# Bulk transfers in the middle of an iteration, and another order of the last two iterations

## The edit

- The residual load xo of block o + 1 is issued late in iteration o + 2 rather than early in the next one; the load xt stands before the gates zz rather than among them.
- The store of the layer-1 output is issued before the eviction of v0 rather than after it; in layer 2 the statistics and the final scaling (yfin) of blocks 8 to 13 move forward in the iteration.
- The casts of the layer-2 weights are issued in iterations 0 to 4, behind GpSimd's copies of the states. The cast of w_out is issued in iteration 8, and its load waits for it with a semaphore of its own.
- In iteration 16, S5's output matmuls y, GELU and the store of g of block 15 stand ahead of the GLA scores. The final scaling of block 14 stands behind the last mix.
- In iteration 17 the output projection of block 15 takes the S5 part first and the head parts as they come; statistics and scaling go slice by slice. The residual of block 15 is taken from xt, which still holds it.
- The final S5 states (xfin) are computed behind the matrix states.

The plans of the PSUM rings, not shown, follow the same order. The diff, cut to its changed lines:

```diff
--- before.py
+++ after.py
...
                         ins.then_inc(P.full, 1)
+        def pe_out_last(o):
+            def part(kind, us):
+                t, hf = int(kind[3]), int(kind[4])
+                for u in us:
+                    ins = mm(P.bank(kind, o)[:, :], mixT[:, u, t * 128:(t + 1) * 128], wout[:, u, hf * 512:(hf + 1) * 512], u == 6, u == 5)
+                return ins
+            kinds = ("out00", "out01", "out10")
+            pe.wait_ge(sm["mix_c"], 2 * (o + 1))
+            for kind in kinds:
+                pe.wait_ge(*P.before(kind, o))
+                part(kind, (6, 7))
+            for j in range(2):
+                pe.wait_ge(*Q.emptied("o%d" % j, o))
+                for kind in kinds:
+                    part(kind, (j, j + 3))
+            pe.wait_ge(*Q.emptied("o2", o))
+            for kind in kinds:
+                part(kind, (2, 5)).then_inc(P.full, 1)
+            pe.wait_ge(*P.before("out11", o))
+            part("out11", (6, 7, 0, 3, 1, 4, 2, 5)).then_inc(P.full, 1)
...
-        def act_y(o):
+        def act_y1(o, t):
             dst = y0 if o < 8 else yp
             r = (o % 8) * 256
+            if o < 8:
+                act.wait_ge(*P.emptied("out%d1" % t, o))
+            else:
+                act.wait_ge(sm["y_fin"], 2 * (o - 8) + t + 1)
+            act.dma_start(out=dst[r + t * 128:r + (t + 1) * 128, :], in_=res(o)[:, t, :]).then_inc(sm["y_out%d" % t], 16)
+        def act_y(o):
             for t in range(2):
-                if o < 8:
-                    act.wait_ge(*P.emptied("out%d1" % t, o))
-                else:
-                    act.wait_ge(sm["y_fin"], 2 * (o - 8) + t + 1)
-                act.dma_start(out=dst[r + t * 128:r + (t + 1) * 128, :], in_=xo[:, t, :]).then_inc(sm["y_out%d" % t], 16)
+                act_y1(o, t)
...
             sp.wait_ge(*P.filled("out11", 7))
+            sp.wait_ge(sm["wocast"], 16 * 2)
             for j in range(4):
...
+            if k == 0:
+                pool.dma_start(out=wb_rb, in_=w_rb[1]).then_inc(sm["wcast"], 16)
             if k < 5:
...
             else:
-                pool.dma_start(out=wb_rb, in_=w_rb[1]).then_inc(sm["wcast"], 16)
-                pool.dma_start(out=wb_out[:, 0:4096], in_=w_out[1][:, 0:4, :].rearrange("p u c -> p (u c)")).then_inc(sm["wcast"], 16)
-                pool.dma_start(out=wb_out[:, 4096:8192], in_=w_out[1][:, 4:8, :].rearrange("p u c -> p (u c)")).then_inc(sm["wcast"], 16)
+                pool.dma_start(out=wb_out[:, 0:4096], in_=w_out[1][:, 0:4, :].rearrange("p u c -> p (u c)")).then_inc(sm["wocast"], 16)
+                pool.dma_start(out=wb_out[:, 4096:8192], in_=w_out[1][:, 4:8, :].rearrange("p u c -> p (u c)")).then_inc(sm["wocast"], 16)
...
             act.wait_ge(*P.filled("glu", o))
-            act.wait_ge(*Q.emptied("y", o))
+            act.wait_ge(*Q.emptied("y", o if o < NB - 2 else NB - 1))
             act.wait_ge(sm["zin"], min(o + 2, NB))
...
             act.activation(out=yst[:, 4:6], in_=yst[:, 2:4], func=AF.Exp, scale=-0.5).then_inc(sm["y_stat"], 1)
+        def act_ystat_last(t):
+            o, i = NB - 1, NB - 9
+            act.wait_ge(sm["mix_c"], 2 * (o + 1))
+            act.wait_ge(*P.emptied("out%d1" % t, o))
+            act.wait_ge(sm["y_fin"], 2 * i)
+            act.wait_ge(sm["y_sq"], 2 * i + t)
+            act.activation(out=ga[:, :].bitcast(BF16), in_=xt[:, t, :], func=AF.Square, accum_out=yst[:, t:t + 1]).then_inc(sm["y_sq"], 1)
+            act.wait_ge(sm["y_sq"], 2 * i + t + 1)
+            act.activation(out=yst[:, 2 + t:3 + t], in_=yst[:, t:t + 1], func=AF.Ln, scale=1.0 / D, bias=EPS).then_inc(sm["y_ln"], 1)
+            act.wait_ge(sm["y_ln"], i + 1 + t)
+            act.activation(out=yst[:, 4 + t:5 + t], in_=yst[:, 2 + t:3 + t], func=AF.Exp, scale=-0.5).then_inc(sm["y_stat"], 1)
...
+        def res(o):
+            return xo if o < NB - 1 else xt
         def dve_out(o, t, hf):
-            if hf == 0:
+            if hf == 0 and o < NB - 1:
                 dve.wait_ge(sm["xo_in%d" % t], 16 * (o + 1))
...
             hs = slice(hf * 512, (hf + 1) * 512)
+            r = res(o)
             dve.wait_ge(*P.filled(kind, o))
-            dve.tensor_tensor(out=xo[:, t, hs], in0=P.bank(kind, o)[:, :], in1=xo[:, t, hs], op=ALU.add).then_inc(P.done(kind, o), 1)
+            dve.tensor_tensor(out=r[:, t, hs], in0=P.bank(kind, o)[:, :], in1=r[:, t, hs], op=ALU.add).then_inc(P.done(kind, o), 1)
...
             dve.tensor_tensor(out=zca[:, 0, :], in0=zca[:, 1, :], in1=zca[:, 2, :], op=ALU.add).then_inc(cy, 1)
-            if a % 8 == 7:
-                l = a // 8
-                xf = sm["xfin"]
-                if l == 1:
-                    dve.wait_ge(sm["state_out"], 16 * 3)
-                for lo, hi in ((0, 64), (64, 0)):
-                    dve.tensor_tensor(out=zca[lo:lo + 64, 3, :], in0=zz[hi:hi + 64, :, 32], in1=ssw[hi:hi + 64, :, 0], op=ALU.mult
-                                      ).then_inc(xf, 1)
-                dve.tensor_tensor(out=zca[:, 4, :], in0=zz[:, :, 32], in1=rotC[:, :, 32], op=ALU.mult).then_inc(xf, 1)
-                dve.wait_ge(xf, 4 * l + 3)
-                dve.tensor_tensor(out=zca[:, 5, :], in0=zca[:, 3, :], in1=zca[:, 4, :], op=ALU.add).then_inc(xf, 1)
+        def dve_xfin(l):
+            xf = sm["xfin"]
+            if l == 1:
+                dve.wait_ge(sm["state_out"], 16 * 3)
+            for lo, hi in ((0, 64), (64, 0)):
+                dve.tensor_tensor(out=zca[lo:lo + 64, 3, :], in0=zz[hi:hi + 64, :, 32], in1=ssw[hi:hi + 64, :, 0], op=ALU.mult
+                                  ).then_inc(xf, 1)
+            dve.tensor_tensor(out=zca[:, 4, :], in0=zz[:, :, 32], in1=rotC[:, :, 32], op=ALU.mult).then_inc(xf, 1)
+            dve.wait_ge(xf, 4 * l + 3)
+            dve.tensor_tensor(out=zca[:, 5, :], in0=zca[:, 3, :], in1=zca[:, 4, :], op=ALU.add).then_inc(xf, 1)
...
-        def dve_yfin(o):
+        def dve_yfin1(o, t):
             i = o - 8
...
                 dve.wait_ge(sm["gfload"], 16)
-            dve.wait_ge(sm["y_stat"], i + 1)
+            dve.wait_ge(sm["y_stat"], i + 1 + (t if o == NB - 1 else 0))
+            dve.scalar_tensor_tensor(out=res(o)[:, t, :], in0=res(o)[:, t, :], scalar=yst[:, 4 + t:5 + t], in1=gfr[:, :], op0=ALU.mult,
+                                     op1=ALU.mult).then_inc(sm["y_fin"], 1)
+        def dve_yfin(o):
             for t in range(2):
-                dve.scalar_tensor_tensor(out=xo[:, t, :], in0=xo[:, t, :], scalar=yst[:, 4 + t:5 + t], in1=gfr[:, :], op0=ALU.mult,
-                                         op1=ALU.mult).then_inc(sm["y_fin"], 1)
+                dve_yfin1(o, t)
...
             if it == 7:
-                act.wait_ge(sm["wcast"], 16 * 13)
+                act.wait_ge(sm["wcast"], 16 * 11)
                 act_w("uc", "uc")
...
                 act_xo(0)
-            elif 0 < o < NB:
-                act_xo(o)
             if S6 is not None:
...
                     act_w("qa", "qa")
+            if a == NB - 1:
+                act_gelu(a)
+                act_gelu2(a)
             if ino:
...
                 act_sq(a, 1)
+            if o == NB - 1:
+                for t in range(2):
+                    act_ystat_last(t)
+                for t in range(2):
+                    act_y1(o, t)
+            elif 8 <= o < NB - 2:
+                act_ystat(o)
+            elif 0 <= o < 8:
+                act_y(o)
             if inb:
...
                 act_sq(a, 2)
-            if ino and o >= 8:
-                act_ystat(o)
-            elif ino:
+            if 8 <= o < NB - 2:
                 act_y(o)
...
                 act_w("v", "v2")
+            if it + 2 < NB:
+                act_xload(it + 2)
             if ina:
                 act_rstd(a, 2)
-            act.preload_act_table_set("silu_and_others")
+            if o == NB - 2:
+                act_ystat(o)
+            if ino and o + 1 < NB - 1:
+                act_xo(o + 1)
+            if it <= NB:
+                act.preload_act_table_set("silu_and_others")
             if inb:
...
                     act_w("z1", "zz1")
-            if it + 2 < NB:
-                act_xload(it + 2)
-            if ina:
+            if 0 <= a < NB - 1:
                 act_gelu(a)
...
                     act_w("z2", "zz2")
-            if ina:
+            if 0 <= a < NB - 1:
                 act_gelu2(a)
-            if ino and o >= 8:
+            if o == NB - 2:
                 act_y(o)
...
                 dve_s_glu(S7)
+            if a == NB - 1:
+                dve_gelu(a)
             if ina:
                 dve_attG(a)
+            if a == NB - 1:
+                dve_gelu2(a)
             if S3 is not None:
...
                 dve_glu(o)
+            if it == NB + 1:
+                dve_s_fin()
             if ina:
...
                 dve_states2(a)
+                if a % 8 == 7:
+                    dve_xfin(a // 8)
```

(34 more changed lines are left out.)

## The computation

```python
def mixer_layer(x, ...):
    h = rmsnorm(x, norm_g)
    p = jnp.einsum('btd,de->bte', h, w_in).astype(f32)
    qa, fa, ia, za, qb, kb, vb, zb, rb, uc, zc = jnp.split(p, _split_points(), axis=-1)
    ...
    o_a, s_hg_new = gated_recurrence(q_a, k_a, ia, log_f, s_hg)
    o_a = head_rmsnorm(o_a, hg_norm_g) * jax.nn.silu(za)
    ...
    o_b, s_gla_new = gated_recurrence(qb * B_DK ** -0.5, kb, vb, log_g, s_gla)
    o_b = head_rmsnorm(o_b, gla_norm_g) * jax.nn.silu(zb)
    y_c, s_re_new, s_im_new = s5_ssm(uc, A_re, A_im, B_re, B_im, C_re, C_im, D, log_dt, s_re, s_im)
    y_c = jax.nn.gelu(y_c)
    y_c = y_c * jax.nn.sigmoid(y_c @ w_glu + b_glu)
    o_c = y_c * jax.nn.silu(zc)
    mix = jnp.concatenate([o_a, o_b, o_c], axis=-1).astype(x.dtype)
    return x + jnp.einsum('bte,ed->btd', mix, w_out), s_hg_new, s_gla_new, s_re_new, s_im_new

for l in range(DEPTH):          # DEPTH = 2
    yp, ... = mixer_layer(yp, zero states, weights of l)
    ys, ... = mixer_layer(ys, given states, weights of l)
y_prompt = rmsnorm(yp, final_norm_g)
y_sample = rmsnorm(ys, final_norm_g)
```

## Baseline

| | before |
|---|---|
| time, median of 3 runs | 1005.15 us (998.56 to 1007.01) |
| the profiled execution's own time | 1010.5 us |
| its span on the slowest core (core 6) | 1009.5 us |
| spans of the eight cores | 973.4 to 1009.5 us |
| PE busy | 770.7 us, 76% |
| DVE busy | 605.2 us, 60% |
| ACT busy | 486.6 us, 48% |
| POOL busy | 312.5 us, 31% |
| granted TensorE clock of the cores | 0.861 to 0.881 |
| DMA | 111.96 MB, mean 111 GB/s |
| chain that ended last | PE 49%, DMA 17%, DVE 12%, issue 8%, SP queue 6%, ACT 6% |

### One profiled run, no edit

How to read it: one execution, slowest core, us unless ns; L and a number is a source line. 1 busy time by engine, 2 the same in 40 slices (tenths; PEclk the granted TensorE clock), 3 DMA queues, 4 the chain that set the end, 5 groups by cost and what they waited for, 6 DMA issues and landing times.

```text
span 1009.5 us, 23872 instructions; the slowest of 8 cores (973.4 to 1009.5 us)
## 1 busy us (share of the span) xinstructions
PE 770.7 (76%) x8206; PEld 524.3 (52%) x8238; DVE 605.2 (60%) x1157; ACT 486.6 (48%) x918; POOL 312.5 (31%) x404
## 2 busy tenths in 40 slices
PE   2341569798989649459797999999899798989553
PEld 1231357475666526337474757576667465655321
DVE  4899146544757345245756675757676575764743
ACT  2251446453736335145454555556556465645243
POOL 6866012122212405406312122122122454541210
PEclk9755888898979878879888999999899899888777
DMA  9984924245261745935657254222222436250322
GB/s 185 205 193 70 152 35 59 59 96 118 59 142 49 124 96 145 136 78 164 154 148 247 103 156 153 62 91 72 90 64 85 106 98 175 73 138 12 98 61 85
DMA packets 113574, 111.96 MB, mean 111 GB/s; under 512 B 78544, under 2 KB 87648, under 8 KB 112704
## 3 DMA queue, kind: packets, MB, share of 16 engines
q0 software_dynamic: 10128, 33.28, 19.0%
q10 hardware_dynamic: 17056, 55.88, 16.5%
q1 hardware_dynamic: 86272, 21.27, 9.9%
HBM read 97.62 MB, written 38.77 MB: 135 GB/s over the span
## 4 chain that ended last, share of the span: by engine, by line
PE 49%; DMA 17%; DVE 12%; issue 8%; SPq 6%; ACT 6%; POOL 1%; ACTq 1%; DVEq 0%; POOLq 0%
PE P_bank L370 35%; PE Q_bank L370 12%; DMA scr_g<-g 7%; DMA gF<-scr_g 5%; SPq L1082 5%; DMA U<-scr_u 3%; DVE wout L738 3%; DVE xo L1577 1%; ACT ga L1248 1%; POOL rs L1643 1%; DMA xt<-xp 1%; ACT rs L1272 1%; DVE mixT L1552 1%; PE P_bank L413 1%; ACT ga L1296 1%
## 5 line engine op out<-in xcount | busy, mean ns | idle before, releaser
L370 PE MATMUL P_bank<-hT,win 128*128 128x256 bf16 x2432 | 294.9, 278 | 15.4 <-ACT up L1149 7.5
L370 PEld LDWEIGHTS P_bank<-hT,win 128*128 128x128 bf16 x2432 | 235.2, 100 | 57.2 <-issue 19.2
L370 PE MATMUL P_bank<-wout,mixT 128*128 128x512 bf16 x496 | 125.4, 412 | 6.8 <-issue 5.5
L370 PE MATMUL P_bank<-win,hT 128*128 128x512 bf16 (+1 forms) x512 | 108.9, 368 | 0.2 <-issue 0.2
L370 PEld LDWEIGHTS P_bank<-wout,mixT 128*128 128x128 bf16 x512 | 51.6, 105 | 74.0 <-issue 28.4
L1643 POOL TENSOR_TENSOR rs<-rs,sz 128x512 f32<-128x512 f32 x48 | 59.0, 1229 | 94.1 <-ACT rs L1275 89.7
L1587 POOL CAST SbH<-S 128x192 bf16<-128x192 f32 x48 | 17.9, 374 | 200.0 <-DVE S L1395 200.0
L1552 DVE SCALAR_TENSOR_TENSOR mixT<-Q_bank,pp,rs 128x256 bf16<-128x256 f32 x96 | 41.7, 477 | 53.0 <-POOL rs L1643 53.0
L370 PEld LDWEIGHTS P_bank<-win,hT 128*128 128x128 bf16 x512 | 52.6, 107 | 39.9 <-issue 17.9
L1335 DVE TENSOR_TENSOR hT<-P_bank,pp 128x1024 bf16<-128x1024 bf16 x32 | 39.2, 1224 | 54.4 <-PE P_bank L413 54.3
L370 PE MATMUL P_bank<-gF,wgl 128*128 128x256 bf16 x64 | 13.4, 349 | 74.7 <-DMA gF<-scr_g 74.7
(11 more groups left out here) (293 smaller groups left out, 1653.5 us busy)
## 6 DMA issues: line engine op xcount, KB each, us to landing
xo<-xp ACTq DMA_DIRECT2D x16, 512.0 KB, 8.2
y<-xo ACTq DMA_DIRECT2D x16, 512.0 KB, 3.5
xt<-y ACTq DMA_DIRECT2D x16, 512.0 KB, 5.0
xo<-y ACTq DMA_DIRECT2D x16, 512.0 KB, 4.8
yp<-xo ACTq DMA_DIRECT2D x16, 512.0 KB, 4.3
xt<-xp ACTq DMA_DIRECT2D x14, 512.0 KB, 13.7
win<-w_in POOLq DMA_DIRECT2D x9, 512.0 KB, 14.3
win<-wb_in ACTq DMA_DIRECT2D x9, 512.0 KB, 8.9
```

The source lines that it names most:

```text
L370: return pe.matmul(out, lhsT=lhsT, rhs=rhs, start=start, stop=stop, skip_group_check=True)
```

## On the chip

The kernel now needs 4.7% less time.

| | before | after |
|---|---|---|
| time, median | 1005.31 us (4 runs, 998.56 to 1007.01) | 966.19 us (4 runs, 954.72 to 995.37) |
| ratio, after to before | | 0.9525, 95% interval 0.9446 to 0.9604 |
| span of the profiled execution, slowest core | 1009.5 us (core 6) | 953.7 us (core 7) |
| mean span of the eight cores | 989.1 us | 945.7 us |
| PE busy | 770.7 us, 76% | 772.9 us, 81% |

Two of the four runs after (995.37 and 974.46) were disturbed on one die, whose cores showed a lower granted clock; the other two took 954.72 and 957.93 us, and every ratio and gain in this document is taken from undisturbed runs. The ratio says 48 us less than 1005 (40 to 56).

What follows compares the result with a forecast made beforehand. TensorE, busy for most of each middle iteration, was seen waiting most for gF, with a serial chain at the end. From 1005 us, 16 at the end and 20 in the middle gave 969; predicted 970, 8 in 10 between 950 and 990.

Steps and rivals of the forecast that it cites:

- the two long waits for gF go, most of 41.4 us: GLU of iterations 5 and 6: TensorE's waits of 16.74 and 24.62 us for gF mostly go, most of 41.4 us.
- the casts go an iteration earlier and behind the state copies: Layer-2 weight casts: issued an iteration earlier and behind the state copies, helping remove most of 41.4 us; no separate size.
- part comes back, as the cast of w_out hits the g round trip in iteration 8 and iteration 0 gets a further cast: Iterations 8 and 0: casts may return part of the 41.4 us, leaving a net of about 20 us.
- denser work is granted a lower clock: Middle of the run: denser work may get a lower clock, returning part of the 41.4 us; no separate size.
- net 20 us in the middle: Middle of the run: shorter gF waits less what returns through casts and clock, about 20 us saved.
- 16 us at the end: Last two iterations: a shorter serial chain from block 14's statistics and last head output to the final scaling, about 16 us saved.
- the statistics and the scaling of block 14: End of the run: these leave the chain ahead of the mix, some 3 us and 2 us.
- Between last head output and projection: End of the run: of 14.7 us about 5 us remain, so 10 us go.
- The way to the other side: ScalarE delayed before evicting v banks, and both casts meeting round trips, take back 42 us: 1031 us; slower, chance 0.03.

## Review

### Why the prediction was right in sum, and where its steps missed

The prediction was 970 us (950 to 990), faster with a chance of 0.93. The kernel went from 1005 to 966 us in the median and by a ratio of 0.9525 (0.9446 to 0.9604), which is 48 us. The sum forecast 36: 20 in the middle, where the two parts measured alone gave 39, and 16 at the end, where the part alone gave 10. The two misses have opposite signs, so that 970 lies so near 966 is in part luck.

**Main cause of the gain.** The fp32 to bf16 casts of the layer-2 weights no longer run beside the transfers that engines wait for in iterations 5 and 6. With this part of the change alone the kernel was 25 us faster (0.9752, 0.9666 to 0.9838), half of the whole. Before, on the slowest core, eight 16 KB stores of g met two casts of 1 MB and took 28.94 us to land, and TensorE stood 24.62 us at the GLU; two casts issued just ahead of the load of gF made that load take 20.26 us and TensorE stand 16.74. After, TensorE has no such wait on the slowest core, and 0.2 and 0.6 us as means over the cores. With all casts taken out (and the layer-2 loads with them) the stretch from the GLU of iteration 2 to that of iteration 6 took 206.9 us, with the casts moved 205.8 to 209.3, with them in place 236.2: nearly all of their cost there was recovered. The moved transfers alone gave 14 us (0.986) and the new order of the last two iterations 10 us (0.9896); the three multiply to the measured whole.

**Step: the two long waits for gF go, most of 41.4 us.** Right. The prediction took them from the slowest core; as means over the eight cores they were 11.2 and 20.1 us, and the stretch became 30.4 us shorter.

**Step: the casts go an iteration earlier and behind the state copies.** The prediction named both moves and gave neither a share. The place behind the copies is only half of the mechanism. With the casts there but still in iterations 1 to 6, the waits for gF fell to 2.2 and 3.1 us, yet the stretch from the GLU of iteration 2 to that of iteration 9 took 387.4 us against 386.7 before: in iteration 6 the cast met the store of the sample tokens' state, on the slowest core GpSimd waited 19.99 us for it, and TensorE 17.88 us behind. The 13 to 23 us that this kernel gained lie before its first GLU. With the casts in the iterations of the change as well, the same stretch took 361.3 us. Leaving iterations 5 to 7, in which those states travel, was needed. The prediction did not have this second round trip.

**Step: part comes back, as the cast of w_out hits the g round trip in iteration 8 and iteration 0 gets a further cast.** Too large, and in another place. The step from 41.4 to a net of 20 us lets up to about 21 us come back; 7.9 us did, between the GLUs of iterations 6 and 9. The wait for gF in iteration 8 did not grow (4.8 us against 4.3). The store of y behind the cast took 18.03 us, and ScalarE, whose next load had been moved up behind that store, waited 7.1 us; that iteration took 54.2 us instead of 47.6 (mean over the cores). It takes both moves: with the casts moved alone it took 47.5, with the transfers moved alone 47.6. The further cast of iteration 0 was no change at all: GpSimd has nothing to wait for at the start, and its first cast was issued at 97.6 us before and at 98.0 us after. Both times it ran beside the load of U of block 0, which took 33.5 and 37.3 us to land on the slowest core; with the first cast issued an iteration later it took 22.9, and the first GLU came 8.5 us sooner. That is the largest piece of the casts' cost that the change left in place.

**Step: denser work is granted a lower clock.** It did not happen. The granted clock of the cores was 0.861 to 0.881 before and 0.878 to 0.898 after; in the stretch that became dense, from the GLU of iteration 2 to that of iteration 6, it rose from 0.873 to 0.917 (means over the cores), with 190.1 and 190.8 us of TensorE work in it. A long wait costs clock as well: at the end of the 24.62 us wait the granted clock was 0.50, and the four GLU matmuls behind it took 1.01 us; without the wait they took 0.6.

**Step: net 20 us in the middle.** This term was too small. Casts and transfers measured 25 and 14 us alone. The prediction gave the transfers no gain of their own. With them alone moved, the short waits for gF of iterations 13 to 16 went from 6.4 us together to 0.5, and TensorE's wait for the attention scores in iteration 12 from 5.8 to 2.8 us (means over the cores); why those scores came sooner, and the rest, was not traced.

**Step: 16 us at the end.** Too large: alone it gave 10 us (0.9896, 0.9836 to 0.9957). The parts, on the slowest cores of the two profiles: the stretch from the GLU of iteration 15 to the last head output fell from 79.0 to 74.1 us, the 5 us that were forecast for the statistics and the scaling of block 14 leaving the chain. Between last head output and projection 7.0 us remained, not 5, so 7.6 us went instead of 10: the forecast counted the scaling, the GLU on VectorE and gaps, and left out ScalarE, which issues the store of block 14 behind the scaling and only then evicts the GLU (0.84 us). And the projection, forecast to stay at 8.56 us, took 10.3 us at a granted clock of 0.71 (before: 0.80); on seven of the eight cores it took 10.0 to 10.3 us, on one 8.7, and before 8.2 to 8.6 on all. The stretch from the projection's end to the kernel's end fell from 8.5 to 7.0 us, 1.5 us where 1.2 was forecast. With this part alone changed, the last GLU came 13.9 us sooner behind the one before, and the way from the last GLU matmuls to the end became 4.9 us longer (means over the cores). In the whole change TensorE stood 5.1 to 5.5 us between those matmuls and the projection, where it had stood at most 0.22 before.

The clocks of the projection, as the windows show them (PE, PEld, DVE, ACT, POOL busy, then granted clock, DMA share and GB/s), of the kernel before and of the kernel after:

```profile
992.40:1000.96 8.56, 8.54 (x31) 3.33 (x30) 3.76 (x6) 4.81 (x9) 0.00 (x0) 0.80 0.00 0
```

```profile
936.40:946.70 10.30, 10.18 (x32) 3.66 (x32) 3.16 (x4) 1.60 (x6) 0.00 (x0) 0.71 0.04 6
```

In shorter windows the clock was 0.50 up to 994.4 us and 1.00 from 996.4 on before, and 0.50 from 936.4 to 942.4 us and 1.00 from there on after. Before, TensorE had stood 10.2 us, then ran the four GLU matmuls and went on to the projection. After, the clock was still 1.00 at 932 to 934 us, TensorE stood 5.16 us, and it was back at 0.50 when the projection began. The estimate from the two rows, 8.56 x 0.80 / 0.71 = 9.6 us, puts about 1.1 of the 1.7 us down to the clock.

**The way to the other side** was ScalarE standing at the scaling and the stores ahead of its evictions, 3 us in each of 14 iterations. At the store of y it stood 5.0 to 8.9 us in one iteration on seven cores, where a cast was in flight. At the scaling in layer 2 it stood, before evicting the v banks, 1 to 5 times on a core, 1.4 to 6.8 us together and 3.4 at the longest.

### What to carry to other kernels

Here no engine waited long for the bulk transfers themselves, and yet without them (and the loads of what they wrote) the kernel was 46 us faster. Before moving such a transfer, list every small transfer on whose landing an engine waits (here g, U, the sample states and the store before a reload), with the time at which each is issued, and put the bulk into a gap of all of them, not of one. Read the issue time of a DMA from the trace: an engine with nothing to wait for issues it far ahead of the iteration in whose code it stands. When two moves are made together, look for the in-order engine that now waits for a store which the other move has slowed.

### What the runs showed of the hardware

GB/s does not show the delay, the busy share does. In the 37 us around the long wait the core's DMA engines were busy 0.88 of the time and moved 145 GB/s; in a stretch of equal length after, they were busy 0.63 and moved 171 GB/s. Within the wait, from 413 to 430 us, the share comes out at 1.04 at 137 GB/s: the engines were busy throughout. Windows of before (two) and after, columns as in the windows above (busy time of PE, PEld, DVE, ACT and POOL, granted clock, DMA share, GB/s):

```profile
400.00:437.00 37.00, 14.25 (x198) 11.23 (x195) 8.46 (x19) 6.27 (x13) 11.03 (x11) 0.76 0.88 145
```

```profile
413.00:430.00 17.00, 1.25 (x21) 0.72 (x18) 1.97 (x5) 0.95 (x3) 4.33 (x3) 0.68 1.04 137
```

```profile
353.00:390.00 37.00, 33.71 (x433) 25.29 (x431) 19.68 (x37) 18.04 (x33) 19.76 (x22) 0.95 0.63 171
```

The queue with the casts kept the engines busy longer for its bytes: over the kernel before, 19.0% of the engines' time for its 33.28 MB (which include the fp32 loads of the layer-1 weights and the sample states), against 16.5% for 55.88 MB on the queue with the activation transfers, about 1.9 times as long per byte.

With two casts beside them, a load of gF (128 KB, median 2.4 us to landing) took 20.26 us, the last of eight stores of g (16 KB each, median 3.3 us) 28.94 us, a store of the sample states (512 KB, median 3.3 us) 14.8 to 22.9 us over the eight cores, and a store of y (512 KB, median 3.5 us) 18.03 us.
